# A raw weight slot more in a float32 decoder trunk on eight cores, in memory taken from the scratch for dynamic DMAs

## The edit

The scratch that the compiler's builder keeps for dynamic DMAs falls to 4096 bytes per partition. The kernel's buffers begin 12,288 bytes lower; the first 8192 bytes hold a new raw slot, `EXTRA`, and all other buffers lie 4096 bytes lower than before. The slot enters the hand-written part of the list once, at unit 53, so that every later entry of that part goes to the unit after the one that had it: `more[4]` takes units 54 and 67 where it took 53 and 66. The ring behind the list has 17 slots where it had 16. `EXTRA` has no entry in `room` and is not held back at its first use.

```diff
-FREED0 = SLOTS + BLOCKS + MORE
+EXTRA = SLOTS + BLOCKS + MORE
+FREED0 = EXTRA + 1
...
-    block, more = range(BLOCK0, MORE0), range(MORE0, FREED0)
+    block, more = range(BLOCK0, MORE0), range(MORE0, EXTRA)
...
-    slot += [0, 1, 2, block[1], block[4], more[6], 0, 1, 2, block[4], more[6], 0, more[4], 1, 2, more[2], more[3],
+    slot += [0, 1, 2, block[1], block[4], more[6], 0, 1, 2, block[4], more[6], 0, EXTRA, more[4], 1, 2, more[2], more[3],
              block[0], more[0], more[1], block[1], block[2], more[6], block[3], 0, more[4], more[7], more[5], block[4]]
...
-        at = [16512]
+        at = [16512 - 12288]
...
+        raw_extra = place("raw_extra", [P, UNIT], F32)
         w_at = at[0]
...
+        raw += [raw_extra]
...
-                elif BLOCK0 <= s < FREED0 and not before:
+                elif BLOCK0 <= s < EXTRA and not before:
                     sp.wait_ge(left_ready, 2 * (s - BLOCK0) + 3)
...
-    nc = bacc.Bacc("TRN2", target_bir_lowering=False, num_devices=CORES)
+    nc = bacc.Bacc("TRN2", target_bir_lowering=False, num_devices=CORES,
+                   dynamic_dma_scratch_size=4096)
```

## What the kernel has to compute

```python
for layer in range(2):
    f1 = swiglu(x, ffn_w_gate[layer, 0], ffn_w_up[layer, 0], ffn_w_down[layer, 0])
    x = layer_norm(ALPHA * x + 0.5 * f1, ln_g[layer, 0], ln_b[layer, 0])
    if layer % 2 == 0:
        m = attention_group_mixer(x, mix_w_in[j], mla_q_norm_g[j], mla_w_uq[j], mla_kv_norm_g[j],
                                  mla_w_ukv[j], mix_w_out[j], cos, sin)
    else:
        m = short_conv_mixer(x, conv_w_in[j], conv_w[j], conv_w_out[j])
    x = layer_norm(ALPHA * x + m, ln_g[layer, 1], ln_b[layer, 1])
    f2 = swiglu(x, ffn_w_gate[layer, 1], ffn_w_up[layer, 1], ffn_w_down[layer, 1])
    x = layer_norm(ALPHA * x + 0.5 * f2, ln_g[layer, 2], ln_b[layer, 2])

def swiglu(x, w_gate, w_up, w_down):
    return (jax.nn.silu(x @ w_gate) * (x @ w_up)) @ w_down
```

## The kernel as it stood

| | before |
|---|---|
| median, lowest and highest of 3 runs | 904.0, 899.79, 905.27 us |
| profiled execution: its own time, span of its slowest core (core 2) | 901.61, 899.4 us |
| spans of the eight cores | 891.1 to 899.4 us |
| PE, DVE, ACT, POOL busy | 95%, 50%, 37%, 5% |
| loaded by the DMA queue of the weights | 176.82 MB |
| chain of waits: share of PE, issue, DVE, DMA | 80%, 9%, 5%, 2% |

### Profiler output for the unedited kernel

One profiled execution on the slowest core, in us unless ns is written; L12 is line 12 of the kernel. 1 busy time (PEld: TensorE's weight loads), 2 busy tenths in 40 slices (PEclk: granted clock), 3 DMA queues, 4 the chain that ended last, 5 costly groups with the idle time before them and its releaser, 6 DMA issues.

```text
span 899.4 us, 9540 instructions; the slowest of 8 cores (891.1 to 899.4 us)
## 1 busy us (share of the span) xinstructions
PE 850.1 (95%) x4100; PEld 614.0 (68%) x4100; DVE 450.3 (50%) x424; ACT 335.6 (37%) x319; POOL 45.1 (5%) x39
## 2 busy tenths in 40 slices
PE   3999999999999999989999987999999999999994
PEld 3888888888888888867778844655565556656541
DVE  3322233222222333588533454888888888863113
ACT  3322222222222222244533353677757777530000
POOL 1000000000000000023000023000000000000000
PEclk9999999999999999999999996999999999999999
DMA  8822222222222222633463363999999999999993
GB/s 258 270 94 93 94 94 94 93 94 94 94 94 93 94 94 71 182 107 125 133 242 100 137 235 121 310 345 340 351 323 342 346 344 333 341 333 328 351 342 142
DMA packets 26841, 181.47 MB, mean 202 GB/s; under 512 B 3292, under 2 KB 3420, under 8 KB 6576
## 3 DMA queue, kind: packets, MB, share of 16 engines
q1 hardware_dynamic: 25504, 176.82, 57.7%
q0 software_dynamic: 1296, 4.05, 1.5%
HBM read 180.60 MB, written 0.26 MB: 201 GB/s over the span
## 4 chain that ended last, share of the span: by engine, by line
PE 80%; issue 9%; DVE 5%; DMA 2%; ACT 2%; POOL 1%; SPq 0%; POOLq 0%; DVEq 0%; ACTq 0%
PE ps L467 25%; PE ps L468 24%; PE ps L469 24%; DMA xn<-x_tokens 2%; PE ps L701 1%; DVE w_lo L1276 1%; PE ps L478 1%; DMA raw_more<-stream 1%; PE ps L847 1%; PE ps L771 1%; DVE prob L1537 1%; DVE stats L1317 1%; PE ps L788 1%; DVE xn L1314 1%; POOL w_lo L1671 1%
## 5 line engine op out<-in xcount | busy, mean ns | idle before, releaser
L1276 DVE TENSOR_TENSOR w_lo<-raw,w_hi 128x2048 fp32r<-128x2048 f32 (+1 forms) x56 | 128.3, 2290 | 137.5 <-ACT w_hi L1017 137.2
L467 PE MATMUL ps<-xT_hi,w_hi 128*128 128x512 f32 x384 | 153.5, 400 | 5.8 <-DVE w_lo L1349 3.0
L468 PE MATMUL ps<-xT_lo,w_hi 128*128 128x512 f32 x384 | 152.9, 398 | 0.0
L469 PE MATMUL ps<-xT_hi,w_lo 128*128 128x512 f32 x384 | 152.7, 398 | 0.0
L1017 ACT ACTIVATE w_hi<-raw 128x2048 fp32r<-128x2048 f32 (+1 forms) x57 | 106.3, 1866 | 120.9 <-PE ps L469 117.5
L1276 DVE TENSOR_TENSOR w_lo<-raw_more,w_hi 128x2048 fp32r<-128x2048 f32 x39 | 89.3, 2291 | 17.5 <-ACT w_hi L1017 17.5
L467 PEld LDWEIGHTS ps<-xT_hi,w_hi 128*128 128x128 f32 x384 | 72.8, 190 | 24.5 <-issue 3.4
L467 PE MATMUL ps<-w_hi,xo_hi 128*66 128x512 f32 x224 | 89.1, 398 | 0.0
L468 PE MATMUL ps<-w_lo,xo_hi 128*66 128x512 f32 x224 | 88.3, 394 | 0.0
L469 PE MATMUL ps<-w_hi,xo_lo 128*66 128x512 f32 x224 | 88.0, 393 | 0.0
L1017 ACT ACTIVATE w_hi<-raw_more 128x2048 fp32r<-128x2048 f32 x41 | 78.4, 1912 | 25.2 <-PE ps L469 18.3
(11 more groups left out here) (196 smaller groups left out, 1100.2 us busy)
## 6 DMA issues: line engine op xcount, KB each, us to landing
raw<-stream SPq DMA_DIRECT2D x57, 1024.0 KB, 6.1
raw_more<-stream SPq DMA_DIRECT2D x56, 1024.0 KB, 19.7
raw_block<-stream SPq DMA_DIRECT2D x39, 1024.0 KB, 19.5
raw_freed<-stream SPq DMA_DIRECT2D x6, 1024.0 KB, 33.5
raw<-stream SPq DMA_DIRECT2D x6, 768.0 KB, 4.9
xn<-x_tokens SPq DMA_DIRECT2D x4, 512.0 KB, 10.4
raw_block<-stream SPq DMA_DIRECT2D x2, 576.0 KB, 14.8
raw<-stream SPq DMA_DIRECT2D x2, 512.0 KB, 15.1
```

The costliest lines, as they stand in the source:

```text
L467: pe.matmul(dst, left[0], right[0], start=first, stop=False, **more)
L468: pe.matmul(dst, left[0], right[1], start=False, stop=False, **more)
L469: return pe.matmul(dst, left[1], right[0], start=False, stop=last, **more)
L1276: dve.tensor_tensor(w_lo[u % SLOTS][:, cut], raw[RAW_SLOT[u]][:, cut], w_hi[u % SLOTS][:, cut], ALU.subtract).then_inc(w_lo_done, 1)
```

## On the chip

Slower: a run takes 0.61% more time than it did.

The changed kernel took 909.69 us (median of 11 runs) against 904.0 us (11 runs); the ratio is 1.0061 with a 95% interval from 1.0042 to 1.0081, that is +5.5 us (3.8 to 7.3). The forecast was 910.5 us and +7.0 us by the sum.

The account below looks back on a forecast made before the run. The prediction took the end to be set by the last weight load's landing, in a race with TensorE. A 10.1 us later start less 3.1 us for one unit gave 904 + 7 = 911 us, taken as 910.5, range 904 to 915.

Parts of the forecast that it names:

- the sum: At the end of the run of loads: 10.1 us later start less 3.1 us for one unit, 7.0 us later.
- the race between the weight loads and TensorE sets the end: From 560 us on, weight loads run at 340 GB/s; TensorE catches up only in the last FFN, waiting 4.8 us.
- the start moves by 10.1 us: At the load of unit 67, held for VectorE's low part of unit 54: 569.95 in place of 559.86 us.
- one unit less to bring saves 3.1 us: Before the run of loads, the extra slot brings one more unit, about 1.05 MB at 340 GB/s: 3.1 us saved.
- the smaller scratch is worth nothing: Smaller scratch touches a few GpSimd transfers off the path: nothing in the sum.
- without a pause: From 560 us on, weight loads run unbroken, DMA share 1.00 at 340 GB/s from 800 to 850 us.
- which nothing behind them gives back: In the last FFN, the late start becomes longer TensorE waits, never made up; 7.0 us later at the run's end.
- The way named for the other side: Queue slack not shown by the profile makes up the late start; only the extra unit counts: 904 - 3 = 901 us.

Follow-up runs that it names:

- a start 21 us late: Kernel before, with unit 66's load also waiting for VectorE's low part of unit 58; ratio 1.0196 (1.0182 to 1.0209), +17.7 us, on another chip.
- the late load: Kernel before, with unit 66's load also waiting for VectorE's low part of unit 54; ratio 1.0078 (1.0051 to 1.0104), +7.0 us.

## Review

### Why the prediction was right in sign and a little high in size

The main cause of the 5.5 us is shown. SyncE issues all weight loads in order, and each waits for its own slot. The new slot was put into the list one place too early. Unit 67 now reuses the slot of unit 54, whose low part VectorE computes only behind the layer norm, in place of that of unit 53, which GpSimd has done some 11 us sooner. That load leaves 22.7 us after the one before it, not 11.7, and all behind it wait with it; the DMA engines have next to nothing to do for the 10 us added. With the two list entries swapped and all else of the change kept, the kernel took 0.9959 of the time before instead of 1.0061: 3.7 us faster in place of 5.5 us slower.

- That the race between the weight loads and TensorE sets the end: held. The loads keep the DMA share at 1.00 from then on, at 338 GB/s here and 340 before. From the start of the second FFN to that of the last all kernels take 252.8 us, however late the loads start (253.2 us with a start 21 us late); the difference appears whole in the last FFN, 69.5 us before and 74.9 after, averaged over the cores. The Trainium skill, in "HBM Reference", section "Specifications (TRN2)", puts the effective rate of a core at about 358 GB/s when both cores of the pair that shares a domain of the memory load. The traces agree as far as they go: while all eight cores load, a core holds 335 to 345 GB/s over stretches of 100 us, in the changed kernel and in the one with the swapped entries.
- That the start moves by 10.1 us: held, 10.2 us on the average core against the start of the second FFN (from -6.3 to +4.0).
- That one unit less to bring saves 3.1 us: held. With the swap that puts the early start back, only this term is left, and it measured 3.7 us (1.8 to 5.5) by the times and 3.0 us by the traces (66.6 against 69.5 us in the last FFN).
- That the smaller scratch is worth nothing: held within its interval. With scratch and addresses alone the ratio was 1.0012 (0.998 to 1.0044).
- That the loads run "without a pause" from the start at 560 us, and that longer waits come "which nothing behind them gives back": this step missed. It made the sum 7.0 us where 5.5 were measured. The kernel before with nothing changed but one wait more, which holds the same load back by 10.3 us, took 7.0 us longer (4.6 to 9.4), and its eight cores, averaged over the runs, ended 8.6 us later (7.5 to 9.6), not 10.3. With a start 21.4 us late it was 17.7 us (16.5 to 18.9), so the second part was paid nearly in full. The traces show where some of it comes back. The run of loads of the kernel before is not unbroken at its start: on core 2 four loads leave from 559.86 us on, and the fifth leaves at 569.98 us, when VectorE has finished the same low part, at 569.95 us, for which the changed kernel holds back its first. So only four loads are sent earlier there than after the change. In the changed kernel the slots behind have come free meanwhile, and seven loads leave within 6 us. In the first 20 us of the run a core then gets 6.18 MB in place of 5.83, in the next 100 us 34.01 in place of 33.79 (rates of these stretches times their length, means of eight cores). That is 0.57 MB, 1.7 us at 340 GB/s. It is no scatter: over these 120 us the three kernels with the early start get 39.60 to 39.63 MB, and the two whose start is 10 us late get 40.16 and 40.21. (The one that starts 21 us late, measured on another chip, gets 39.6 again.)
- From the start of the run to the last awaited unit the changed kernel takes 319.0 us in place of 324.0: 4.9 us less before rounding. The missing unit is 3.1 of it and 1.8 is left, which the 0.57 MB account for. So the sum by the traces is 10.2 - 3.1 - 1.8 = 5.3 us, and the forecast left out the last term. The measured interval of 3.8 to 7.3 us doesn't by itself tell 5.3 from 7.0; the averages over all cores of the late load do tell 8.6 from 10.3.
- The way named for the other side, slack in the queue that would make up the late start and leave 901 us: it exists only to those 1.8 us. A time near its 901 us was measured (902.2 us) only in the kernel in which the start isn't late.

Two things stay open. When only the load is late, the slowest core ends 7.0 us later and the average core 8.6: the cores of a run lie closer together (the slowest 4.4 us above the mean of its run, where it was 5.8 before), and no run says why. And whether a later start gives back some 2 us once, or a small share of the delay, is not settled by two delays measured on two chips.

### What to carry to other kernels

When buffers are handed out by a list and filled in order, an extra buffer is not worth one transfer by itself: inserting it shifts every later reuse by one, and one reuse that now waits for a late reader holds back every load behind it. So look, at each place where the queue goes idle, at which slot its next load takes and which engine frees it; here the same buffer was worth 3.7 us or cost 5.5 us by its place in the list. An idle DMA queue hundreds of microseconds ahead of the end is paid at the end, nearly in full, if from there on the loads run at their full rate and TensorE catches up with them.

### What the runs showed of the hardware

TensorE's stretch between the starts of the second and the last FFN took 252.7 to 252.9 us on every core of the kernel before, of the changed kernel and of the one with scratch and addresses alone. The DMA engines were busy for a share of 0.97 to 1.00 of it, and the loads of the changed kernel lay some 7 us further behind (10.2 - 3.1): when such loads into other buffers landed made no difference to TensorE. With 4096 bytes of scratch for dynamic DMAs per partition GpSimd's transfers of up to 512 KB took no longer to issue, 576 ns before and 575 after.
